# A two-block transformer on one core: norms inside the projections, stores on another queue, an output weight split earlier

## The chip, the core and the metric

The kernel runs on one core of a Trainium2 chip. The metric is device time in microseconds (us). The engines are TensorE (PE, with its weight loads as PEld), VectorE (DVE), ScalarE (ACT), GpSimd (POOL) and SyncE (SP), which only issues DMAs here. DMAs are issued from the queues of SP, ACT and POOL.

## What is computed

Two transformer blocks in fp32 on 1024 tokens of width 1024. Block 1 is one layer: a modulated norm, a projection to 2208 columns, two kinds of attention, an out-projection with a gate, a mixture of experts and a closing norm:

```python
h = rms_norm(x, g_mix[l]) * (1.0 + sc_a) + sh_a
proj = jnp.einsum('bsd,dc->bsc', h, w_in[l])
...
x = x + gt_a * mixed
h2 = rms_norm(x, g_ffn[l]) * (1.0 + sc_m) + sh_m
x = x + gt_m * expert_choice_ffn(h2, w_router[l], b_router[l], w_gate[l], w_up[l], w_down[l])
return rms_norm(x, g_final)
```

Block 2 has two layers, with 256 context tokens beside the 1024. Each norms and modulates both, projects them to 3584 columns, runs a differential attention (its weight `lam` comes of four small vectors), a grouped one and one over a neighbourhood, each gated by `silu`, and adds the gated out-projection. Only the first layer updates the context:

```python
h = rms_norm_2(x, norm_g[l]) * (1 + sc[:, None]) + sh[:, None]
hc = rms_norm_2(ctx, norm_g[l]) * (1 + sc_c) + sh_c
... = split_proj(h @ w_in[l])
y = jnp.concatenate([ya, yb, yn], axis=-1) @ w_out[l]
x = x + gt[:, None] * y
```

## The kernel before

The program is a chain of stages. Each is a block of its own, in which the five engines run their own lists of instructions and meet by semaphores; the block ends when all engines have arrived. Order within an engine is the order in which its list is written, and so it is for the DMAs of a queue.

A token tile is 128 tokens: 8 tiles of x (`x_sb`, 1024 columns each) and 2 of the context (`ctx_sb`). A product in fp32 is made of three passes over a high and a low part: the high part is a copy (ACT), the low part the difference (DVE or POOL).

The stages, with their places in the profiled span: modulation and angles to 91; `stage_norm` (L360) to 116; `stage_product` (L470, products L509) to 321; heads to 472; attention of block 1 (`am`, `stage_attention`, L981) to 935; out-projection (`stage_out`, L1245) to 1044; router, choice and experts to 1792; `stage_close1` (L1810), the closing norm, to 1822; then two layers of norm, `stage_project2` (products L1977, its block ends at L1926), attention (`aa`) and `stage_out`: 1823 to 3123 and 3124 to 4302.

`stage_norm` has the sums of squares from the stage before. For each tile DVE scales a copy `xn` (L429), PE transposes it in eight pieces into PSUM (`n_ps`, L455), and DVE and ACT take four pieces each, multiply and add the modulation's columns (L436, L407) and write `hT`. In block 2 SP stores x and context to DRAM (`x_d`, `ctx_d`) there, whole; the out-projection reads them back later, while `x_sb` serves as space for the high part. `stage_close1` loads x by tiles, sums the squares (ACT, L1845), normalises in place (DVE, L1872) and sums again.

`stage_project2` takes column tiles of 512 in the order `COLUMN_TILES`, the ten token tiles of each; the second half of one column tile alternates with the first half of the next. A step is 24 products. Tiles 0, 2, 4 and half of 5 are queries and keys ("QK"): ACT squares, DVE norms and rotates, PE transposes, POOL splits them (L172, L174) and stores both parts to `z_d` (L2118). The rest is raw: ACT copies it to one of two buffers and POOL stores it to `proj` (L2111). Weights go through three buffers; ACT and POOL split them (L2123), DVE the first (L2042). Results stand in four PSUM banks.

`stage_attention` works by pairs of heads; two operand slots are loaded by SP, one ahead. A finished tile is stored by POOL (L1228) from a ring of four. `stage_out` splits its weight at its start (ACT L1305, DVE L1334), and in block 2 loads the lambda vectors first (L2145) and works out lambda (L2149 to L2158). Its first transposes are L1280, its products L1296. The last one stores the result by POOL (L2204).

Of the kernel before, what the change touches and what calls it, by code (L numbers as in the profile page):

```python
# [26 lines left out]
F32 = mybir.dt.float32  # L27
# [7 lines left out]
P = 128  # L35
D = 1024
# [39 lines left out]
COLUMN_TILES = (1, 0, 3, 2, 6, 4, 5)  # L76
# [59 lines left out]
def _build(nc, a, k, out, ctx):  # L136
# [223 lines left out]
    def stage_norm(name, sources, g_row, hT, copies=(), ahead=None):  # L360
# [4 lines left out]
        kept = sem(f"{name}_kept")  # L365
        load, gcol, sq_in, sq_out = sem(f"{name}_ld"), sem(f"{name}_g"), sem(f"{name}_var"), sem(f"{name}_root")
        xn_full = sem(f"{name}_xn")
        t_full, a_free, v_free = sem(f"{name}_t"), sem(f"{name}_afree"), sem(f"{name}_vfree")
        n_src = len(sources)
        with nc.sbuf_tensor(f"{name}_cols", [P, 3 * n_src, KC], F32) as cols, \  # L370
                nc.sbuf_tensor(f"{name}_rt", [P, 16], F32) as rt, \
                nc.sbuf_tensor(f"{name}_r", [P, 16], F32) as r, \
                nc.sbuf_tensor(f"{name}_tmp", [P, 16], F32) as tmp, \
                nc.sbuf_tensor(f"{name}_xnb", [P, 2, D], F32) as xn, \
                nc.psum_tensor(f"{name}_ps", [P, 2, KC, P], F32) as ps, nc.Block() as block:
            total = sum(s[1] for s in sources)

            @block.sync
            def _(sp):
                with nc.allow_non_contiguous_dma(reason="1024 gains, one a row"):  # L380
                    for i, (_, _, row, sc, sh) in enumerate(sources):
                        sp.dma_start(cols[:, 3 * i, :], columns(g_row)).then_inc(load, 16)
                        sp.dma_start(cols[:, 3 * i + 1, :], columns(mod_d[row:row + 1, sc:sc + D])).then_inc(load, 16)
                        sp.dma_start(cols[:, 3 * i + 2, :], columns(mod_d[row:row + 1, sh:sh + D])).then_inc(load, 16)
                if ahead is not None:
                    ahead(sp)
                for dst, src in copies:
                    sp.dma_start(dst.rearrange("(t p) d -> p t d", p=P), src[:, :].rearrange("p (t d) -> p t d", d=D))\
                        .then_inc(kept, 16)
                sp.wait_ge(load, 48 * n_src)  # L390
                if copies:
                    sp.wait_ge(kept, 16 * len(copies))

            @block.scalar
            def _(act):
                act.wait_ge(sq_in, 1)
                scalar.activation(rt[:, 0:total], squares[:, 0:total], ACT.Sqrt)
                act.drain().then_inc(sq_out, 1)

                at = 0  # L400
                for i, (_, tiles, *_) in enumerate(sources):
                    if i == 0:
                        act.wait_ge(gcol, 1)
                    for t in range(tiles):
                        act.wait_ge(t_full, at + 1)
                        for c in range(KC // 2, KC):
                            scalar.activation(hT[:, c, at * P:(at + 1) * P], ps[:, at % 2, c, :], ACT.Identity,  # L407
                                              scale=cols[:, 3 * i + 1, c:c + 1], bias=cols[:, 3 * i + 2, c:c + 1])
                        act.drain().then_inc(a_free, 1)
                        at += 1  # L410

            @block.vector
            def _(dve):
                vector.tensor_scalar(squares[:, 0:total], squares[:, 0:total], 1.0 / D, EPS, ALU.mult, ALU.add)
                rstd(dve, sq_in, sq_out, squares[:, 0:total], rt[:, 0:total], r[:, 0:total], tmp[:, 0:total], 1)
                dve.wait_ge(load, 48 * n_src)
                for i in range(n_src):

                    vector.scalar_tensor_tensor(cols[:, 3 * i + 1, :], cols[:, 3 * i + 1, :], 1.0,
                                                cols[:, 3 * i, :], ALU.add, ALU.mult)  # L420
                dve.drain().then_inc(gcol, 1)

                tiles_of = [(i, src, t) for i, (src, tiles, *_) in enumerate(sources) for t in range(tiles)]

                def scaled(at):
                    i, src, t = tiles_of[at]
                    if at >= 2:
                        dve.wait_ge(t_full, at - 1)
                    vector.tensor_scalar(xn[:, at % 2, :], src[:, t * D:(t + 1) * D], r[:, at:at + 1], None, ALU.mult)  # L429
                    dve.drain().then_inc(xn_full, 1)  # L430

                def modulated(at):
                    i = tiles_of[at][0]
                    dve.wait_ge(t_full, at + 1)
                    for c in range(KC // 2):
# [6 lines left out]
                for at in range(total):  # L442
                    if at + 1 < total:
                        scaled(at + 1)
# [1953 lines left out]
```

## Time and profile before

| | us |
|---|---|
| runs | 4307.77, 4303.00, 4307.61; median 4307.61 |
| profiled execution | 4303.49 |
| its span | 4301.7 |
| mean granted TensorE clock | 0.921 of full speed |
| busy: PE, PEld | 3607.9, 2975.7 |
| busy: DVE, ACT, POOL | 2565.4, 2070.9, 1025.2 |

Span and busy times are those of one execution. A timeline row says when an instruction began, how long it took, its engine and line, what it wrote and read, and in brackets how long the engine stood idle ahead of it and what ended that. "q" behind an engine's name is its sequencer: issuing DMAs, or a DRAIN, in which an engine waits at the end of a block until its own work is done.

### The profile page before, as it was taken

The numbers are of one execution on the slowest core, as the hardware profiler recorded it, in microseconds if no ns is written. First come the engines' busy times: TensorE is split into PE (matmuls) and PEld (weight loads), VectorE is DVE, ScalarE is ACT, GpSimd is POOL, SyncE is SP. The second block draws the span as 40 slices with busy tenths as digits, with TensorE's granted clock in tenths as the row PEclk, the third lists the DMA queues.
The fourth block names the chain that finished last, engine by engine and source line by source line (L and its number), as shares of the span: only waits on it lengthen the run. The fifth ranks groups of instructions, "written<-read, shape, count | busy, mean of one in ns | idle before, by whom it ended". The sixth has DMA issues, their size and how long they took to land. (4 is left out here: it accounts for less than half of the span.)

```text
span 4301.7 us, 68958 instructions
## 1 busy us (share of the span) xinstructions
PE 3607.9 (84%) x24823; PEld 2975.7 (69%) x24823; DVE 2565.4 (60%) x4482; ACT 2070.9 (48%) x3653; POOL 1025.2 (24%) x964
## 2 busy tenths in 40 slices
PE   3997699988579999589995999974979996999748
PEld 3994487766468888468884778753768875788637
DVE  1205365543677888457645777655558755777654
ACT  1315456751057777542223666654442224766542
POOL 0212100000036656225551000000025560000002
PEclk8998899998689999789997999987989997999989
DMA  7127733313969999433326324431233326244413
GB/s 274 57 85 229 211 79 79 80 38 114 362 255 390 397 396 396 155 141 111 106 76 184 73 59 92 88 64 62 67 134 110 113 79 176 61 91 91 92 47 95
DMA packets 329465, 624.68 MB, mean 145 GB/s; under 512 B 118692, under 2 KB 174916, under 8 KB 328100
## 3 DMA queue, kind: packets, MB, share of 16 engines
q1 hardware_dynamic: 290272, 502.07, 36.7%
q0 software_dynamic: 35040, 104.50, 8.0%
q10 hardware_dynamic: 3812, 13.69, 1.0%
q8 instruction: 198, 3.24, 0.3%
q14 instruction: 143, 1.17, 0.1%
HBM read 486.20 MB, written 133.97 MB: 144 GB/s over the span
## 5 line engine op out<-in xcount | busy, mean ns | idle before, releaser
L1207 ACT ACTIVATE aa_prob<-aa_ps,aa_nm 128x256 f32<-128x256 f32 (+2 forms) x680 | 474.1, 697 | 281.1 <-DVEq L1158 242.5
L1078 PE MATMUL aa_ps<-aa_op 128*128 128x512 f32 (+2 forms) x1408 | 376.4, 381 | 194.8 <-DVEq L1166 126.3
L1157 DVE TENSOR_REDUCE aa_nm<-aa_ps 128x1 f32<-128x1280 f32 (+1 forms) x252 | 346.1, 1373 | 200.7 <-PE aa_ps L1078 188.3
L1078 PEld LDWEIGHTS aa_ps<-aa_op 128*128 128x128 f32 x1408 | 237.2, 194 | 314.9 <-issue 156.2
L1977 PE MATMUL pr_ps<-pr_wH,hT_part 128*128 128x512 f32 (+1 forms) x1120 | 428.7, 383 | 0.0
L1729 ACT ACTIVATE ex_high<-ex_ring 128x2048 fp32r<-128x2048 f32 x192 | 368.7, 1920 | 97.9 <-PE ex_pg L1705 40.1
L1775 DVE TENSOR_TENSOR ex_ring_part<-ex_ring,ex_high 128x2048 fp32r<-128x2048 f32 x144 | 373.8, 2596 | 51.5 <-ACTq L1730 39.8
L1108 PE MATMUL aa_po<-aa_pT,aa_op 128*64 128x128 f32 x5552 | 389.9, 283 | 0.0
L1089 PE MATMUL aa_ps<-ident,aa_prob 128*128 128x128 f32 x2776 | 378.5, 280 | 6.3 <-ACTq L1211 6.2
L1977 PE MATMUL pr_ps<-pr_wH,x_sb_part 128*128 128x512 f32 x896 | 359.4, 401 | 19.9 <-DVEq L2053 19.9
L1977 PE MATMUL pr_ps<-pr_ws_part,x_sb_part 128*128 128x512 f32 x896 | 353.1, 394 | 0.0
L1108 PEld LDWEIGHTS aa_po<-aa_pT,aa_op 128*64 128x64 f32 x5552 | 301.5, 139 | 59.5 <-issue 45.0
L1089 PEld LDWEIGHTS aa_ps<-ident,aa_prob 128*128 128x128 f32 x2776 | 326.5, 145 | 16.5 <-ACTq L1211 10.0
L1670 POOL TENSOR_TENSOR ex_ring_part<-ex_ring,ex_high 128x2048 fp32r<-128x2048 f32 x48 | 239.9, 4998 | 217.6 <-ACTq L1730 217.6
L1165 DVE COPY aa_pT<-aa_ps 128x768 f32<-128x768 f32 (+1 forms) x320 | 255.3, 798 | 47.1 <-PE aa_ps L1089 10.8
L1195 ACT ACTIVATE aa_pT<-aa_ps 128x512 f32<-128x512 f32 (+2 forms) x360 | 193.9, 539 | 144.4 <-PE aa_ps L1089 133.1
L1977 PEld LDWEIGHTS pr_ps<-pr_wH,hT_part 128*128 128x128 f32 x1120 | 211.4, 189 | 44.8
L1296 PE MATMUL o_ps<-o_wH,o_yT 128*128 128x512 f32 x832 | 231.4, 396 | 0.0
L1078 PE MATMUL am_ps<-am_op 96*128 96x512 f32 (+1 forms) x640 | 184.8, 419 | 36.6 <-DMA am_op<-k_mla 30.2
L1977 PEld LDWEIGHTS pr_ps<-pr_wH,x_sb_part 128*128 128x128 f32 x896 | 169.5, 189 | 56.0 <-DVEq L2048 20.6
L1228 POOL DMA_DIRECT2D att<-aa_o x108 | 58.4, 541 | 628.4 <-DVEq L1146 627.0
L1977 PEld LDWEIGHTS pr_ps<-pr_ws_part,x_sb_part 128*128 128x128 f32 x896 | 169.7, 189 | 34.1
(300 smaller groups left out, 7158.3 us busy)
## 6 DMA issues: line engine op xcount, KB each, us to landing
ex_ring<-in_w_gate SPq DMA_DIRECT2D x64, 1024.0 KB, 10.2
ex_ring<-in_w_up SPq DMA_DIRECT2D x64, 1024.0 KB, 8.7
ex_ring<-in_w_down SPq DMA_DIRECT2D x64, 1024.0 KB, 8.5
aa_op<-z_d SPq DMA_DIRECT2D x120, 320.0 KB, 9.4
z_d<-pr_zT POOLq DMA_DIRECT2D x120, 256.0 KB, 3.1
pr_ws<-in_w_in SPq DMA_DIRECT2D x14, 2048.0 KB, 9.1
mod_w<-in_w_ada SPq DMA_DIRECT2D x10, 2048.0 KB, 13.8
rt_mw<-in_w_ada SPq DMA_DIRECT2D x8, 2048.0 KB, 16.9
```

The costliest lines, as they stand in the source:

```text
L1078: mm = tensor.matmul(ps[:, base[h] + at:base[h] + at + m], q.bitcast(F32R), kk.bitcast(F32R), start=i == 0, stop=i == len(ab) - 1)
L1089: mm = tensor.transpose(ps[:, cols], prob[:, cols], ident[:, :])
L1108: mm = tensor.matmul(po[j * dv:(j + 1) * dv, 0:P], v[:, key, j * dv:(j + 1) * dv], pT[:, m % 2, j, at:at + P], start=c == 0, stop=c == len ...
L1157: vector.tensor_reduce(most, scores[:, 0:g_.count[t]], AX.X, ALU.max, negate=True)
L1165: vector.tensor_copy(pT[:, g // 2 % 2, j, c0:c1], ps[:, base[g] + c0:base[g] + c1])
L1195: scalar.activation(pT[:, g // 2 % 2, j, c0:c1], ps[:, base[g] + c0:base[g] + c1], ACT.Copy)
L1207: scalar.activation(prob[:, base[h] + c0:base[h] + c1], ps[:, base[h] + c0:base[h] + c1], ACT.Exp, bias=nm[:, h % 4:h % 4 + 1], scale=-1.0 ...
L1296: mm = tensor.matmul(ps[:, t % 2, cols], yT[:, t % 2, part, c, :].bitcast(F32R), w[:, c, cols].bitcast(F32R), start=c == 0 and i == 0, sto ...
L1670: pool.tensor_tensor(w_part[:, c % SL].bitcast(F32R), w_sb[:, c % SL], wH[:, c % HL], ALU.subtract)\
L1729: scalar.activation(wH[:, c % HL].bitcast(F32R), w_sb[:, c % SL], ACT.Copy)
L1775: vector.tensor_tensor(w_part[:, c % SL].bitcast(F32R), w_sb[:, c % SL], wH[:, c % HL], ALU.subtract)
L1977: mm = tensor.matmul(ps[:, g % 4, c0:c1], x.bitcast(F32R), w[:, i % WS, kk, c0:c1].bitcast(F32R), start=kk == 0 and m == 0, stop=kk == KC ...
```

## The change

- **Norms.** `stage_norm` is gone. A class `Opening` does its work inside the first column tile of `stage_product` and of `stage_project2`: PE transposes tile t+1 (`pe_turn`) ahead of the products of tile t, ACT and DVE modulate it, then high and low parts follow. In block 2 a tile is scaled in place, so DVE waits for that tile's own store to `x_d` (`kept[t]`). Columns are loaded on ACT's queue.
- **Closing norm of block 1.** `stage_close1` is gone. In the first layer the same class does it by groups of tiles, (0), (1), (2), (3, 4), (5, 6), (7), between the steps: sums on ACT, root, Newton and normalisation on DVE, sums again, root again.
- **Weights of the projections.** The first comes in four pieces and its low part is made by POOL; the second and third are asked for after the stores of x.
- **Queue of the stores.** Attention's tiles (ring of six in place of four), `proj`, `z_d` and the result are stored from SP's queue, in its list between the loads.
- **Column tiles.** Tile 6, all raw, changes places with tile 5, so it is the last.
- **Output weight.** It is loaded at the third tile of the attention, and POOL makes both its parts during the last pair of heads, the high one in the operand slot that is free then. Lambda is worked out in the attention, at its 40th slot and after.
- **Out-projection.** SP loads tiles 0 and 1 ahead of the gates.

```diff
-COLUMN_TILES = (1, 0, 3, 2, 6, 4, 5)
+COLUMN_TILES = (1, 0, 3, 2, 5, 4, 6)
...
-    def stage_norm(name, sources, g_row, hT, copies=(), ahead=None):
...
+    class Opening:
...
+            self.groups = [(0, 1), (1, 2), (2, 3), (3, 5), (5, 7), (7, ST)] if close else []
...
+        def keep_tile(self, sp, at):
+            i, _, t = self.tiles_of[at]
+            if self.close and i == 0:
+                sp.wait_ge(self.normed, at + 1)
+            sp.dma_start(self.keep[i][t * P:(t + 1) * P, :], self.tile(at)).then_inc(self.kept[at], 16)
...
+        def act_group(self, act, what, g):
+            t0, t1 = self.groups[g]
+            if what == "close":
+                self.act_sums(act, t0, t1, self.ss, self.xl)
+                self.act_root(act, t0, t1, self.ss)
+            else:
+                act.wait_ge(self.normed, t1)
+                self.act_sums(act, t0, t1, squares)
+                self.act_root(act, t0, t1, squares)
...
+        def dve_scale(self, dve, at):
+            if self.keep:
+                dve.wait_ge(self.kept[at], 16)
...
+        def pe_turn(self, pe, at):
+            pe.wait_ge(self.xn_full, at + 1)
+            if at:
+                pe.wait_ge(self.a_out, at)
+                pe.wait_ge(self.v_out, at)
+            for c in range(KC):
+                mm = tensor.transpose(self.ps[:, c, :], self.scaled(at)[:, c * P:(c + 1) * P], ident[:, :])
+            mm.then_inc(self.t_full, 1)
...
+                    g_, p, t, _ = steps[2 * m]
+                    sp.wait_ge(od, m + 1)
+                    sp.dma_start(g_.addr(p)[3][t * P:(t + 1) * P, :], o[:, m % OR]).then_inc(st[m % OR], 16)
...
             def _(pool):
-                for m in range(M):
-                    g_, p, t, _ = steps[2 * m]
-                    pool.wait_ge(od, m + 1)
-                    pool.dma_start(g_.addr(p)[3][t * P:(t + 1) * P, :], o[:, m % OR]).then_inc(st[m % OR], 16)
...
+                pool.wait_ge(w_in, 16)
+                pool.wait_ge(pv, unit_end[-2])
+                for c in range(KC):
+                    pool.tensor_copy(wH[:, c, :].bitcast(F32R), w_sb[:, c, :]).then_inc(w_split, 1)
+                    pool.wait_ge(w_split, 2 * c + 1)
+                    pool.tensor_tensor(w_part[:, c, :].bitcast(F32R), w_sb[:, c, :], wH[:, c, :], ALU.subtract)\
+                        .then_inc(w_split, 1)
...
+                        if i == 0 and t + 1 < ST2:
+                            op.pe_turn(pe, t + 1)
...
+                        if places[g][0] == 0 and t + 1 < ST2:
+                            op.act_modulate(act, t + 1)
+                            features(t + 1)
+                            op.act_ahead(act, t + 1)
                         act.wait_ge(mm_done, g + 1)
```

The orders of the engines show it at three places. On DVE, in the first layer's norm and projection, the norm's scaling into `n_xnb` and the modulation from `n_ps` alternated, for each tile. Before:

```order
L419 SCALAR_TENSOR_TENSOR n_cols<-n_cols 128x8 x2
L429 TENSOR_SCALAR n_xnb<-x_sb,n_r 128x1024 x2
L436 TENSOR_SCALAR hT<-n_ps,n_cols 128x128 x4
L429 TENSOR_SCALAR n_xnb<-x_sb,n_r 128x1024
L436 TENSOR_SCALAR hT<-n_ps,n_cols 128x128 x4
```

After, from the modulation of tile 2 on (`pr_nps` is the transposed tile, `pr_nss` the closing norm's sums, `pr_z` holds its gains):

```order
L536 TENSOR_SCALAR hT<-pr_nps,pr_cols 128x128 x4
L2158 TENSOR_TENSOR hT_part<-hT,x_sb_part 128x8x128
L472 TENSOR_SCALAR pr_nss<-pr_nss 128x2
L349 RECIPROCAL pr_nr<-pr_nrt 128x2
L351 TENSOR_TENSOR pr_ntm<-pr_nr 128x2
L353 TENSOR_TENSOR pr_ntm<-pr_ntm,pr_nss 128x2
L355 TENSOR_SCALAR pr_ntm<-pr_ntm 128x2
L357 TENSOR_TENSOR pr_nr<-pr_nr,pr_ntm 128x2
L485 SCALAR_TENSOR_TENSOR x_sb<-x_sb,pr_nr,pr_z 128x1024 x2
L472 TENSOR_SCALAR squares<-squares 128x2
```

The low part and the closing norm of tiles 3 and 4 now stand between two modulations. On SP, at the end of the first layer's attention and the start of its out-projection. Before:

```order
L1053 DMA aa_op<-proj 128x10x64 x2
L981 UNCONDITIONAL_BRANCH
L1260 UNCONDITIONAL_BRANCH
L2145 DMA o_lv<-in_lambda_q_2 128x32 x2
L2145 DMA o_lv<-in_lambda_k_2 128x32 x2
L2146 DMA o_sg<-in_diff_subln 128x64
L2168 DMA o_maps<-maps_d 128x512
L2169 DMA o_y<-att 128x768
```

After:

```order
L1181 DMA aa_op<-proj 128x10x64 x2
L1193 DMA att<-aa_o 128x128 x21
L1113 UNCONDITIONAL_BRANCH
L1400 UNCONDITIONAL_BRANCH
L2257 DMA o_maps<-maps_d 128x512
L2258 DMA o_y<-att 128x768
L2260 DMA o_gin<-proj 128x256
```

The stores came to the front of the block's end, and the lambda loads are gone from the start of the next. On POOL, in the same attention. Before:

```order
L2118 DMA z_d<-pr_zT 128x2x128 x2
L1926 UNCONDITIONAL_BRANCH
L1223 UNCONDITIONAL_BRANCH
L1228 DMA maps_d<-aa_o 128x128 x40
L1228 DMA att<-aa_o 128x128 x60
L981 UNCONDITIONAL_BRANCH
```

After:

```order
L172 CAST pr_zT<-pr_zT 128x512
L174 TENSOR_TENSOR pr_zT<-pr_zT 128x512
L1984 UNCONDITIONAL_BRANCH
L1369 UNCONDITIONAL_BRANCH
L1374 CAST aa_op<-w_out 128x1024
L1376 TENSOR_TENSOR w_out_part<-w_out,aa_op 128x1024
```

Stores have left the queue, and copies and differences of the output weight have come, eight of each.

## Rows read from the trace of the kernel before

**Rows 1.** The page, part 1: busy time, share of the span, instructions.

```profile
PE 3607.9 (84%) x24823; PEld 2975.7 (69%) x24823; DVE 2565.4 (60%) x4482; ACT 2070.9 (48%) x3653; POOL 1025.2 (24%) x964
```

**Rows 2.** POOL's instructions at three lines: nanoseconds least, median, most; first and last start.

```profile
L981 POOLq DRAIN  x3: 5274/6581/8214, 929.7 to 4152.9; - x3
...
L1245 POOLq DRAIN  x3: 34/46/5269, 935.2 to 4296.2; - x3
...
L1926 POOLq DRAIN  x2: 3808/3808/3808, 2283.0 to 3557.4; - x2
```

**Rows 3.** Timeline (columns: start us, us) at the end of block 1's attention.

```profile
935.26 0.33 SPq L2266 DMA_DIRECT2D o_y<-att  x1
...
940.59 1.97 PE L1280 MATMUL o_tp<-ident,o_y 128*128 128x128 f32 x8 [13.88 <-DVEq L159]
```

**Rows 4.** Timeline at the ends of block 2's attentions, the first layer and the second.

```profile
2949.19 0.47 PE L1117 MATMUL aa_pf<-ident,aa_oT 128*128 128x128 f32 x1 [0.40 <-ACTq L1189]
...
2961.09 0.83 SPq L2145 DMA_DIRECT2D o_lv<-in_lambda_q  x2
...
2974.44 0.23 DVE L2149 TENSOR_TENSOR o_lp<-o_lv 128x64 f32<-128x64 f32 x1 [1.22 <-DMA o_g<-mod_d]
...
2983.01 1.97 PE L1280 MATMUL o_tp<-ident,o_y 128*128 128x128 f32 x8 [33.35 <-DVEq L1346]
...
4180.14 1.12 PE L1280 MATMUL o_tp<-ident,o_y 128*128 128x128 f32 x4 [30.26 <-DVEq L1346]
```

**Rows 5.** Timeline at the end of the first layer's projection.

```profile
2266.08 0.40 PE L1977 MATMUL pr_ps<-pr_wH,hT_part 128*128 128x512 f32 x1
...
2287.04 3.60 SPq L1051 DMA_DIRECT2D aa_op<-z_d  x8
```

**Rows 6.** Timeline of PE at the first instruction after four stops, and of one tile's transposes.

```profile
120.05 0.64 PE L509 MATMUL p_ps<-p_wH,p_hH 128*128 128x368 f32 x1 [5.46 <-DVEq L555]
...
1830.05 0.47 PE L455 MATMUL n_ps<-ident,n_xnb 128*128 128x128 f32 x1 [49.54 <-DVEq L430]
...
1834.39 1.09 PE L455 MATMUL n_ps<-ident,n_xnb 128*128 128x128 f32 x8 [0.66 <-DVEq L430]
...
1863.58 0.77 PE L1977 MATMUL pr_ps<-pr_wH,x_sb_part 128*128 128x512 f32 x1 [10.66 <-DVEq L2053]
...
3163.36 0.76 PE L1977 MATMUL pr_ps<-pr_wH,x_sb_part 128*128 128x512 f32 x1 [9.22 <-DVEq L2053]
```

**Rows 7.** Windows of block 1's product: busy time (count) by engine, granted clock, DMA.

```profile
120.10:125.60 5.50, 5.50 (x23) 5.50 (x24) 5.02 (x5) 5.00 (x6) 0.00 (x0) 0.67 0.01 3
...
126.00:313.00 187.00, 187.00 (x1124) 187.00 (x1124) 19.80 (x28) 31.01 (x47) 40.17 (x25) 1.00 0.22 73
```

**Rows 8.** Groups by line, shapes apart: busy us, mean ns, idle before.

```profile
L518 ACT ACTIVATE p_hH<-hT 128x1024 fp32r<-128x1024 f32 x8 | 8.5, 1060 | 1.1 <-PEq L375 0.4
...
L548 DVE TENSOR_TENSOR hT_part<-hT,p_hH 128x1024 fp32r<-128x1024 f32 x8 | 11.2, 1399 | 2.4 <-ACTq L519 1.6
...
L571 POOL TENSOR_TENSOR p_ws_part<-p_ws,p_wH 128x736 fp32r<-128x736 f32 x20 | 35.5, 1773 | 233.3 <-ACTq L526 233.3
...
L1845 ACT ACTIVATE cl_sqr<-x_sb 128x1024 f32<-128x1024 f32 x16 | 16.9, 1057 | 4.6 <-DMA x_sb<-x_d 3.5
...
L1872 DVE SCALAR_TENSOR_TENSOR x_sb<-x_sb,cl_r,cl_gf 128x1024 f32<-128x1024 f32 x8 | 10.3, 1285 | 0.9
```

**Rows 9.** Timeline near the end of the first layer's projection: POOL and DVE side by side.

```profile
2264.10 0.74 POOL L174 TENSOR_TENSOR pr_zT<-pr_zT 128x256 fp32r<-128x256 f32 x1
...
2264.11 0.74 DVE L357 TENSOR_TENSOR pr_r<-pr_r,pr_tm 128x4 f32<-128x4 f32 x1
```

**Rows 10.** DMA issues, us to landing: the page, then 1943 to 1953 us alone.

```profile
proj<-pr_raw POOLq DMA_DIRECT2D x54, 256.0 KB, 2.3
...
proj<-pr_raw POOLq DMA_DIRECT2D x1, 256.0 KB, 6.5
...
pr_ws<-in_w_in SPq DMA_DIRECT2D x1, 2048.0 KB, 9.0
```

More of the change, by code:

```diff
@@ L358, in newton @@
         dve.drain()
-    def stage_norm(name, sources, g_row, hT, copies=(), ahead=None):
[L365 to L435, printed above, removed]
-                        vector.tensor_scalar(hT[:, c, at * P:(at + 1) * P], ps[:, at % 2, c, :],
-                                             cols[:, 3 * i + 1, c:c + 1], cols[:, 3 * i + 2, c:c + 1],
-                                             ALU.mult, ALU.add)
-                    dve.drain().then_inc(v_free, 1)
-                scaled(0)
-                for at in range(total):
-                    if at + 1 < total:
-                        scaled(at + 1)
-                    modulated(at)
-            @block.tensor
-            def _(pe):
-                for at in range(total):
-                    pe.wait_ge(xn_full, at + 1)
-                    if at >= 2:
-                        pe.wait_ge(a_free, at - 1)
-                        pe.wait_ge(v_free, at - 1)
-                    for c in range(KC):
-                        mm = tensor.transpose(ps[:, at % 2, c, :], xn[:, at % 2, c * P:(c + 1) * P], ident[:, :])
-                    mm.then_inc(t_full, 1)
@@ L490, in _ @@
             def _(sp):
+                for i in range(NP_):
+                    ahead(sp, 0, i)
+                ahead(sp, 1)
                 for n in range(2, tiles):
@@ L530, in _ @@
                     weights_high(0, i)
-                for t in range(1, nt):
-                    features(t)
                 for n in range(tiles):
@@ L544, in _, with low @@
             def _(dve):
-                for t in range(nt):
+                def low(t):
                     tok = slice(t * P, (t + 1) * P)
@@ L1362, in _ @@
                         dve.drain().then_inc(summed, 1)
-            if store:
-                @block.gpsimd
-                def _(pool):
-                    for t in range(nt):
-                        pool.wait_ge(summed, t + 1)
-                        store(pool, t, stored)
-                    pool.wait_ge(stored, 16 * TC * nt)
     def stage_router(affT):
@@ L1876, in stage_project2 @@
-    def stage_project2(l, hT, hT_part, ring, last):
+    def stage_project2(l, hT, hT_part, ring, ahead, opening, last):
         n = f"pr{l}"
@@ L2009, in _ @@
                     weights_high(0, kk)
-                for t in range(1, ST2):
-                    features(t)
                 for g in range(len(steps) + LAG + 1):
```

571 lines of the change are left out of this document (365 added, 206 removed).

## The prediction

> **What bounds the kernel now.** I read the page's first part, then the PE side of the timeline at each change of stage, then the DRAIN rows of POOL at the ends of the blocks, then the groups by line for what the new places will hold.
>
> TensorE is busy 84% of the span [rows 1], so the kernel is bound by TensorE except where it stands still, and the change aims at nothing but these stops. The profiled execution took 4303.5 us, of which 4301.7 is the span; the sum below is made against it. The median of the three runs shown is 4.1 higher, so I put the forecast between the two. Two runs of this kernel can be told apart by about 0.2%, 8.6 us.
>
> The stops are of four kinds. **Ends of blocks**: every stage is a block that ends when all engines have arrived, and POOL's own DRAIN there takes 5.3 to 8.2 us after an attention, 3.8 after a projection and 5.3 at the very end [rows 2]. **Starts of the out-projections**: after the last attention product of the first layer at 2949.7, TensorE idles 33.35 us, of which 8.2 are the DRAIN and 21.9 lie between the stage's first issue at 2961.1 and the first transpose at 2983.0 [rows 4]; in the second layer 30.26, in block 1 13.9 [rows 3, 4]. **Tails of the projections**: the last product ends at 2266.5, the next block begins at 2287.0 [rows 5]. **Norms**: 49.54 us before the first norm of block 2, 10.66 and 9.22 between a norm and its projection, 5.46 in block 1 [rows 6].
>
> **The change, part by part.**
>
> *DRAINs.* The attentions, the second layers' projections and the last out-projection lose all their POOL stores, so POOL has nothing to drain. What stands at the end instead is SP's wait for the last store to land, which POOL had too, ahead of its DRAIN. Gain: 5.27 + 8.21 + 6.58 for the attentions, 5.27 at the end, 2 x 3.81 for the projections = **33.0 us**. The DRAIN is not a constant price for a store (3.81 follows 120 stores, 5.27 follows 64), so I use the rows singly. If some part remains on another engine, the least is 0.
>
> *Out-projections.* The split of the output weight and the lambda set-up are gone from their starts, and tile 0's loads come first. In the first layer 21.9 us become: about 5.8 for the loads to land, and of the 8.57 us from the first lambda product to the transposes all but about 1.45 of lambda itself [rows 4], together 12.9: gain 9.0. In the second layer the same 12.9 stands against about 20.5 (30.26 of idle less the DRAIN and some 3 of the end): 7.6. The wait of the second tile behind the first's gate (about 10 us of idle) is in both kernels. In block 1 the first transposes come at 940.59, 5.3 after the block's first issue at 935.26 [rows 3]; there is only a load to wait for, so about 1.7 there and 1.5 in the first product, which ran behind the split: 3.2. Sum **19.8 us**.
>
> *Tails.* Tile 6, which goes out raw, now comes last in place of tile 5, half of which has to be normed, rotated, turned, split and stored behind the last product. Behind the last product come an eviction (0.4), an issue (0.6), the landing (2.3 [rows 10]) and the barrier, 4.5 us with the margins in place of 20.6. Less the DRAIN counted above: 12.3 each, **24.6 us** in two layers. What covers tile 5's work is ten steps of tile 6, over 50 us.
>
> *First product (block 1).* Before, step 0 of 24 products began at 120.05 and needed 5.5 us at a granted clock of 0.67; the other 1124 took 187.0 at 1.00 [rows 7], 4.0 a step, so step 7 ended at 154. After, tile 0 alone is normed first; POOL then splits four pieces at 1.77 each [rows 8], so step 0 ends near 109.5; each next tile costs a turn of eight transposes, about 1 us (1.09 [rows 6]), beside its 4.0; the chain of modulation (1.6), features (1.06) and low part (1.40) [rows 8] is 4.1. At 5.0 a step, step 7 ends at 144.5. Of these 9.4 I take **8 us** (2 to 12), since the low part is here beside POOL's splits.
>
> *Second layer's opening (layer 1).* Step 0 ended near 3170, 6.5 us after its start [rows 6]. After: the store of tile 0 must land before it is scaled in place, then turn, modulation, features, eight POOL pieces of 1.3 (the 1.77 at 512 columns for 736): 3146. That is 23 gained; nine turns give 9 back, and ACT, whose next job is the second weight, waits for it behind 9 MB of stores and loads, with step 1's eviction queued behind: another 10. **4 us** (0 to 12).
>
> *First layer's opening with block 1's close.* Step 0 ended near 1870. After, about 10 us of context sums, columns and the second tile's sums and 30 of tile 0's own chain follow the block's start at 1793: 1833, so 37 gained. Turns give 9 back. Then the close works by groups in a ping-pong of ACT and DVE: for two tiles four square-sums of 1.06 + 0.19, two normalisations of 1.29 [rows 8], two roots and Newton steps of about 2.2, some 12 us, and a tile can only be scaled in place when its store has landed. A step covers 5.5 of it. I put the stops at 5, 15, 10 and 1.5 for the last four groups, the third and fourth tile's highest, since their stores stand behind the second weight, and 1 for the clock after them. With the stops' 31.5 and the clock's 1 that gives **a loss of 4 us** (a gain of 10 to a loss of 15).
>
> The last stores' issues are as many on SP as they were on POOL; I count nothing there beyond the DRAIN.
>
> *Added.* The split on POOL is eight copies and eight subtractions of 128x1024, about 33 us of POOL in a last pair of some 50, off the path by itself. But DVE stands still beside it: the product of 128x4 at 2264.11 took 0.74 us, exactly as POOL's subtraction beside it [rows 9]. The Trainium skill ("SBUF — State Buffer", section "SBUF: two separate sides") calls the port pair of DVE and GpSimd an exclusive lock that is held for a whole instruction, against a DVE operation with two SBUF inputs; the trace's 0.74 and 0.74 agree. If each of the eight subtractions (about 2.5 by the 1.77 for 736 columns) held DVE once, that would be 20 us in each attention, of which TensorE sees what the ring of tiles doesn't take up. Bounds 0 and 20 for each of three; nearest is the small end, since few DVE operations there read SBUF twice: 2 each, **6 us**.
>
> Stores on SP's queue share it with the loads. In a projection ACT waits for the store before last, DVE behind ACT. With the weight load under way a raw store on POOL's own queue took 6.5 us for the usual 2.3 [rows 10]. On SP's queue it may wait for the load's remainder: at most the load's own 9.0 [rows 10] for each of eight loads, 72, of which a step of 5.5 us covers most. I take **3 us** (0 to 28, at 3.5 a load).
>
> **Sum:** 33.0 + 19.8 + 24.6 + 8 + 4 - 4 - 6 - 3 = 76.4. 4303.5 - 76.4 = 4227; on the median's scale 4231. Forecast **4229 us**.
>
> **Rivals.**
>
> *Openings cost more.* The groups of the close don't run in the shade of steps but stop TensorE for their whole 12 us each, and the turns and the second weight's wait take what block 1 and layer 1 gain: 18 + 8 + 4 = 30 us, 4259. For it: 49.54 us of idle [rows 6] are a chain of ACT and DVE that the change doesn't shorten, only spreads. Against: tile 0's product waits for one tile's chain and no longer for eight.
>
> *Openings hide well.* The close's 31.5 us of stops stay in the shade, the second weight comes in time (12) and block 1 gets 4 more: 48 us better, 4181.
>
> *Stops return elsewhere.* POOL's DRAINs vanish and the wait for the landing of SP's queue, which now holds loads and stores, takes their place: 33 us lost, 4262. For it: each block also waited for landings before. Against: 935.26 is just when POOL's DRAIN ends [rows 2, 3].
>
> *Stores in line behind loads.* Each ring served in order, eight loads of 9 us: 69 us more than I took, 4298, no change. The Trainium skill ("DMA: Bandwidth & Descriptors", section "Queues, rings and completion order") gives SP's queue one row of rings, and has each DMA engine take the rows that have work in turn, packet by packet; a store in the load's own row gets no turn of its own. That speaks against the move; by it the time would be those 4298. The 6.5 for 2.3 [rows 10] shows the sharing with a row of its own, and no run here shows the other.
>
> *The clock, slower than before.* TensorE's first step after the norm ran at 0.67 granted, the rest at 1.00 [rows 7]. If the products of the first columns, broken up by turns and waits, all stay at 1.2 GHz, each takes twice its time: 8 x 4.0 + 2 x 10 x 5.5 = 142 us more, 4371. It decides from 54% of them on, where the 76 are eaten. Against: between turns there are whole steps of 4 to 5.5 us of products.
>
> **How the numbers follow.** Forecast 0.47; openings cost more 0.25; hide well 0.07; stops return 0.08; stores in line 0.05; the clock 0.08. Faster by over 0.2%: 0.47 + 0.25 + 0.07 + 0.08 = 0.87; same 0.05; slower 0.08. The range takes in the forecast with its bounds, the costlier openings and the returning stops, 0.80: 4190 to 4280.
>
> **What would show it.** Right: POOL's DRAINs at the ends of attentions under 0.1 us; the block after a projection 4 to 6 us after its last product; first transposes of the second layers' out-projections 13 us after their first issue; step 7 of the first product near 144; steps of layer 0's first column with two stops of 10 to 15. Wrong: SP's last wait as long as the DRAINs were; products of 128x512 at 0.4 us in the first columns; ACT's evictions in the projections waiting for stores; DVE's short operations in the last pairs at 1 us and more.

## The result, and the profile after

The changed kernel takes **4276.24 us** (median, 4274.80 to 4284.15) beside 4305.56 us before it: ratio **0.9936** [0.9919, 0.9953]. It is faster, by 29 us and not by the 76 of the forecast. The time lies in the range; the size is wrong, and 47 us are to be found. The profiled execution is the one of 4284.15 us (span 4282.3, mean granted clock 0.923), 8 us above the median, so single stages below may be a few us long.

The page of after, part 1, answers [rows 1]; POOL's instructions at the ends of the attentions (L1113) and of the projections (L1984), in nanoseconds least, median, most, answer [rows 2]:

```profile
PE 3620.2 (85%) x24823; PEld 2978.7 (70%) x24823; DVE 2488.6 (58%) x4498; ACT 2047.5 (48%) x3639; POOL 806.1 (19%) x484
...
L1113 POOLq DRAIN  x3: 34/34/34, 909.0 to 4128.4; - x3
...
L1984 POOLq DRAIN  x2: 34/34/34, 2275.5 to 3546.8; - x2
```

TensorE does the same number of products; POOL has half as many instructions, and its DRAINs are gone. The timeline of after at the starts of the three out-projections and at the end of layer 0's projection answers [rows 3 to 5]:

```profile
935.06 1.97 PE L1423 MATMUL o_tp<-ident,o_y 128*128 128x128 f32 x8 [6.64 <-DVEq L159]
...
2288.34 0.40 PE L2086 MATMUL pr_ps<-pr_wH,hT_part 128*128 128x512 f32 x1
2291.91 3.58 SPq L1179 DMA_DIRECT2D aa_op<-z_d  x8
2306.91 2.50 PE L1222 MATMUL aa_ps<-aa_op 128*128 128x512 f32 x6 [18.17 <-DMA aa_op<-z_d]
...
2961.69 0.32 SPq L2257 DMA_DIRECT2D o_maps<-maps_d  x1
...
2973.78 1.97 PE L1423 MATMUL o_tp<-ident,o_y 128*128 128x128 f32 x8 [14.89 <-DVEq L1467]
...
4163.85 1.97 PE L1423 MATMUL o_tp<-ident,o_y 128*128 128x128 f32 x8 [14.82 <-DVEq L1467]
```

The idle times ahead of the out-projections went from 13.88, 33.35 and 30.26 us to 6.64, 14.89 and 14.82. The block behind a projection begins 3.2 us after the last product (2288.74 to 2291.91), where it took 20.6 before [rows 5]. All that works. The loss is at the starts of the projections. PE there (columns as before: start, length, engine, line, tiles, idle before and what ended it):

```profile
107.06 1.97 PE L546 MATMUL p_nps<-ident,p_xnb 128*128 128x128 f32 x8 [9.20 <-DVEq L530]
...
1827.90 1.97 PE L546 MATMUL pr_nps<-ident,x_sb 128*128 128x128 f32 x8 [49.04 <-DVEq L530]
...
3118.70 1.97 PE L546 MATMUL pr_nps<-ident,x_sb 128*128 128x128 f32 x8 [8.80 <-DVEq L530]
3150.91 1.97 PE L546 MATMUL pr_nps<-ident,x_sb 128*128 128x128 f32 x8 [30.24 <-DVEq L530]
3153.74 0.76 PE L2086 MATMUL pr_ps<-pr_wH,x_sb_part 128*128 128x512 f32 x1 [0.86 <-POOL pr_ws_part L2230]
```

In layer 1 tile 0 is turned at 3118.70, and then TensorE stands still for 30 us before tile 1. In layer 0 the first tile comes no sooner than before, after 49.04 us of idle for 49.54 [rows 6]. ACT and DVE at the same places say why:

```profile
1798.71 13.82 ACTq L398 DMA_DIRECT2D pr_cols<-mod_d  x2
...
1814.05 1.06 ACT L423 ACTIVATE hT<-ctx_sb 128x1024 f32<-128x1024 f32 x1 [50.51 <-issue]
...
3115.67 0.40 ACTq L398 DMA_DIRECT2D pr_cols<-in_norm_g  x1
3116.10 3.62 ACTq L398 DMA_DIRECT2D pr_cols<-mod_d  x2
3119.75 1.99 ACTq L398 DMA_DIRECT2D pr_cols<-in_norm_g  x1
3121.77 14.56 ACTq L398 DMA_DIRECT2D pr_cols<-mod_d  x2
...
3148.22 0.24 DVE L493 SCALAR_TENSOR_TENSOR pr_cols<-pr_cols 128x8 f32<-128x8 f32 x2 [29.60 <-DMA pr_cols<-mod_d]
```

These are the loads of the modulation's columns and the norm's gains: six loads of 4 KB in a layer. The change put them on ACT's queue. Their issue alone holds ACT for 20.6 us in layer 1, and the last lands at 3148.2, 32.5 us after the first was issued; tile 0 waits for them. In layer 0 ACT can't begin its first sum of squares until 1814.05, since it is issuing until then. Before, the same six loads stood first on SP's queue in the norm's stage, and they were in use 5.9 us after the first was issued:

```profile
3124.18 0.38 SPq L382 DMA_DIRECT2D n_cols<-in_norm_g  x1
...
3130.07 0.25 DVE L419 SCALAR_TENSOR_TENSOR n_cols<-n_cols 128x8 f32<-128x8 f32 x2 [4.12 <-DMA n_cols<-mod_d]
```

What they meet there is in the DMA view of after, from 3115 to 3149 us and then from 3125 to 3132 us alone (queue: packets, MB, share of the time of 16 DMA engines; q1 is SP's, q10 is ACT's):

```profile
q1 hardware_dynamic: 6052, 10.76, 89.4%
q10 hardware_dynamic: 6240, 0.02, 11.1%
```

```profile
q1 hardware_dynamic: 850, 2.76, 99.0%
q10 hardware_dynamic: 850, 0.00, 7.3%
```

A column is written element by element, so 0.02 MB are 6240 packets, and beside them SP's queue moved 6052 packets of weights and stored tiles. While SP's queue is full, the two pass one for one: 850 and 850 here, 1233 and 1234 in layer 0 from 1800 to 1810 us. Where it isn't full, more of ACT's pass: 2338 beside 962 from 3118 to 3125 us. In the whole stretch a packet of q1 holds a DMA engine 80 ns (89.4% of 16 x 34 us, by 6052) and one of q10 9.7 ns. An estimate from this: 390 packets of q10 for each engine, each with one of q1 ahead of it, take 35 us, near the 32.5 that the loads took. The Trainium skill ("DMA: Bandwidth & Descriptors", section "Queues, rings and completion order") says that a DMA engine goes round the rows which have work, packet by packet; the 850 and 850 agree with it. The prediction used this very rule against the stores and not for the columns.

### The profile page after: what moved, and what is told of

It is laid out like the page before. It is cut to its first block and busy times, and to the rows that moved or that the text cites. A ratio compares the mean times of both kernels' runs of the same rounds, so it can differ in the third digit from the quotient of the medians.

```text
span 4282.3 us, 69089 instructions
## 1 busy us (share of the span) xinstructions
PE 3620.2 (85%) x24823; PEld 2978.7 (70%) x24823; DVE 2488.6 (58%) x4498; ACT 2047.5 (48%) x3639; POOL 806.1 (19%) x484
## 5 line engine op out<-in xcount | busy, mean ns | idle before, releaser
L1374 POOL CAST aa_op<-w_out 128x1024 fp32r<-128x1024 f32 x16 | 16.6, 1039 | 1183.9 <-PE aa_po L1252 1183.9
L1222 PEld LDWEIGHTS am_ps<-am_op 96*128 96x128 f32 (+1 forms) x640 | 112.1, 191 | 80.7 <-DMA am_op<-k_mla 30.9
```

Source lines behind the costliest of these rows:

```text
L1222: mm = tensor.matmul(ps[:, base[h] + at:base[h] + at + m], q.bitcast(F32R), kk.bitcast(F32R), start=i == 0, stop=i == len(ab) - 1)
```

## Experiments

**Where the columns stand.** Theory: they crawl because bulk runs beside them. First, they are issued on SP, ahead of the bulk of its queue:

```diff
-                self.load_columns(act)
...
+                op.load_columns(sp)
                 for i in range(NP_):
                     ahead(sp, 0, i)
...
                     op.load_tile(sp, 0)
+                    op.load_columns(sp)
                     op.load_tile(sp, 1)
...
-                    for t in range(2):
-                        op.keep_tile(sp, t)
+                    op.keep_tile(sp, 0)
+                    op.load_columns(sp)
+                    op.keep_tile(sp, 1)
```

> One part undone: the modulation's columns are loaded on SP's queue again, ahead of the weights and stores, no longer on ACT's. In the changed kernel the modulation of tile 0 waited for these columns until 104.5 us, 1830 us and 3148 us, with ACT itself held for 13.8 and 14.6 us in issuing two of them. Theory (the columns crawl because they go beside megabytes on SP's queue): they land some 4 us after the block's start; about 8 us come back in block 1, 15 in layer 0 and 22 in layer 1, 4276 - 45 = 4231. Rival (the openings lose by their chains of ACT and DVE, the wait for columns only hides them): at most 10 us, 4266 or more.

Measured: 4249.89 us (4244.15 to 4250.25), ratio 0.9866 [0.985, 0.9883]. Some 26 us come back. The DMA view of layer 1's opening (KB each, median us to landing), after (3100 to 3160 us) and then with the columns on SP (3085 to 3140):

```profile
pr_cols<-mod_d ACTq DMA_DIRECT2D x4, 4.0 KB, 17.3
```

```profile
pr_cols<-mod_d SPq DMA_DIRECT2D x4, 4.0 KB, 2.8
```

By TensorE's times the product of block 1 ends at 305.1 in place of 314.1, and from the last product ahead to the last product of the projection it is 502.8 us in place of 509.9 (layer 0) and 426.8 in place of 444.9 (layer 1). The theory is right in kind, at some 60% of its size (26 of 45 us); in layer 1 the second step now takes 16.6 us where it took 8.1 after: ACT waits 7.1 us there for the second weight, a wait that doesn't show after. What is left shows in new waits of this kernel, DVE for tile 0's store and ACT for the second weight, both in layer 0:

```profile
1809.37 0.75 DVE L527 TENSOR_SCALAR x_sb<-x_sb,pr_nr 128x1024 f32<-128x1024 f32 x1 [11.02 <-DMA x_d<-x_sb]
...
1839.47 2.83 ACT L2117 ACTIVATE pr_wH<-pr_ws 128x512 fp32r<-128x512 f32 x4 [7.79 <-DMA pr_ws<-in_w_in]
```

**Queue or company?** The columns stay on ACT's queue, and SP's bulk waits until they have landed:

```diff
+                sp.wait_ge(op.load, 48)
...
+                    sp.wait_ge(op.load, 96)
```

> The columns stay on ACT's queue, but SP holds its weights and all but the first tile's load or store until they have landed. If the traffic beside them is what makes them crawl: ACT's issues take 0.4 to 0.8 us each in place of up to 14.6, and 25 to 40 us come back, 4236 to 4251, since the weights start later. If ACT's queue itself is slow for them: the issues stay long, the weights come later still, 4276 to 4295.

Measured: 4245.37 us (4244.37 to 4250.21), ratio 0.9863 [0.9846, 0.9879], as good as on SP. ACT and DVE in layer 1 of this kernel:

```profile
3096.58 1.76 ACTq L398 DMA_DIRECT2D pr_cols<-mod_d  x2
...
3100.42 0.24 DVE L493 SCALAR_TENSOR_TENSOR pr_cols<-pr_cols 128x8 f32<-128x8 f32 x2 [3.69 <-DMA pr_cols<-mod_d]
```

The same two issues that held ACT 14.56 us take 1.76, and DVE waits 3.69 in place of 29.60. So ACT's queue isn't slow; what costs is the traffic beside it.

**The order of SP's list.** On top of the columns on SP, its list follows what tile 0 and the first steps ask for:

```diff
                     op.load_tile(sp, 0)
-                    op.load_columns(sp)
+                    op.load_final(sp)
                     op.load_tile(sp, 1)
+                    op.load_columns(sp)
+                    op.load_tile(sp, 2)
                     for i in range(4):
                         ahead(sp, 0, i)
-                    for t in range(2, ST):
+                    for t in range(2):
+                        op.keep_tile(sp, t)
+                    for t in range(3, 5):
+                        op.load_tile(sp, t)
+                    ahead(sp, 1)
+                    for t in range(5, ST):
...
-                    for t in range(2, ST2):
+                    for t in range(2, 4):
                         op.keep_tile(sp, t)
+                    ahead(sp, 1)
+                    for t in range(4, ST2):
```

> The columns on SP as in the run that moved them there, and SP's list in the two projection openings put in the order in which tile 0's chain and the first steps ask: layer 0 loads x tile 0, the final scale, tile 1, the columns, tile 2, the first weight, stores tiles 0 and 1, loads tiles 3 and 4, the second weight, then the rest; layer 1 stores tile 0, reads the columns, stores tile 1, then the first weight, tiles 2 and 3, the second weight, then the rest. Theory (the queue's order is what is left of the loss): tile 0's wait for its own store in layer 0 (11.0 us) and the waits for the second weight (7.8 us in layer 0, 7.1 us in layer 1) go, together about 26 us, so 4224 us beside 4250. Rival (the chain of sums, roots and transposes of the tiles sets the openings, and a load that comes sooner only makes another wait longer): 4245 us or more, with the openings' lengths within 5 us of those of the run before it.

Measured: 4235.47 us (4232.42 to 4240.40), ratio 0.9842 [0.9826, 0.9859]: 14 of the 26 us, between the two. Layer 0 went from 502.8 to 489.1 us, layer 1 only from 426.8 to 425.5. PE in layer 0 of this kernel:

```profile
1802.27 1.97 PE L545 MATMUL pr_nps<-ident,x_sb 128*128 128x128 f32 x8 [34.18 <-DVEq L529]
...
1826.49 1.97 PE L545 MATMUL pr_nps<-ident,x_sb 128*128 128x128 f32 x8 [6.40 <-DVEq L529]
...
1843.13 1.97 PE L545 MATMUL pr_nps<-ident,x_sb 128*128 128x128 f32 x8 [7.67 <-DVEq L529]
...
1868.40 1.97 PE L545 MATMUL pr_nps<-ident,x_sb 128*128 128x128 f32 x8 [9.66 <-DVEq L529]
```

The first turn comes 34.18 us after the experts' last product, not 41.88 as with the columns on SP alone. The stops for the groups of the closing norm stay: 6.4, 7.7 and 9.7. In layer 1 ACT's wait of 7.1 us for the second weight shrinks to 1.5 at most, but another comes in its place, for a raw tile's store on SP's queue:

```profile
3126.72 0.60 ACT L2147 ACTIVATE pr_raw<-pr_ps 128x512 f32<-128x512 f32 x1 [7.03 <-DMA proj<-pr_raw]
```

**The closing norm apart.** As the last kernel, with `stage_close1` back as a stage of its own (SP's list in layer 0 is then the one of layer 1):

```diff
+        stage_close1()
...
-            close = None if l else (x_d, a["g_final"].rearrange("(o d) -> o d", o=1))
+            close = None
```

> As the run with the reordered openings, but the first block's closing norm is a stage of its own again, as before the change: SP loads the tiles there, ACT sums them, and layer 0's projection opening has only its own norm inside. Theory (the close inside costs about what it takes away): before the change the close stage and the projection's own norm together held TensorE for some 83 us at the start of the stage, and the opening after it had two stops of 5 and 10 us less, so within 8 us of the run with the reordered openings, between 4220 and 4235 us. Rival (the close inside is a plain gain of its own stage's 30 us): 4250 us or more. Rival on the other side (the close in the blocks' opening costs more than its stage did): 4215 us or less.

Measured: **4215.99 us** (4212.79 to 4224.55), ratio **0.98** [0.9782, 0.9817]. It is the fastest of all, 19 us below the kernel with the closing norm inside, a little below the theory's 4220 and at the edge of the rival on the other side. PE in layer 0:

```profile
1809.04 1.97 PE L545 MATMUL pr_nps<-ident,x_sb 128*128 128x128 f32 x8 [46.09 <-DVEq L529]
1815.42 1.97 PE L545 MATMUL pr_nps<-ident,x_sb 128*128 128x128 f32 x8 [4.41 <-DVEq L529]
...
1838.77 1.10 PE L545 MATMUL pr_nps<-ident,x_sb 128*128 128x128 f32 x8 [0.62 <-DVEq L529]
...
1854.41 1.97 PE L545 MATMUL pr_nps<-ident,x_sb 128*128 128x128 f32 x8 [2.61 <-DVEq L529]
```

The first turn is 11.9 us later (46.09 for 34.18), and for that the three stops of 6.4, 7.7 and 9.7 us shrink to none, 0.6 and 2.6. Layer 0 takes 479.1 us for 489.1. That is 10 of the 19; the rest is spread over stages that the two kernels share (3.8 from the router to the experts, 1.7 in layer 1's projection, and less), and is not ascribed here.

**Which column tile is last.** After, with the old order of tiles:

```diff
-COLUMN_TILES = (1, 0, 3, 2, 5, 4, 6)
+COLUMN_TILES = (1, 0, 3, 2, 6, 4, 5)
```

> One part undone: the column tiles go in their old order, with half of tile 5, which has to be normed, rotated and split, last. Theory (the raw tile last makes the tail short, and putting 5 beside 2 and 4 costs the steps something): the two tails return by 12.3 each, 7 come back in the steps: 4276 + 18 = 4294. Rival (the tails were mostly POOL's DRAIN and POOL's stores, which are gone anyway): at most 5 us more, 4281.

Measured: 4278.06 us (4275.72 to 4282.61), ratio 0.9934 [0.9917, 0.995], the same as after: the theory's 4294 is missed. The rival's bound of 4281 holds, but not its reason, since the tails do return. From the last product to the first product of the attention it is 27.5 and 26.7 us in place of 18.2 and 16.9, so the new order does gain 9 in each tail. But the projection of layer 1 takes 434.9 with the old order and 444.9 with the new, and of layer 0 508.8 and 509.9: it costs 11 there. In the traces 8 us of net gain are left for the new order, and the first layer's attention takes them back, 642.6 us here and 652.0 after, with the same instructions at another granted clock (0.98 and 0.94, below). The medians stand 2 apart, so whether the new order gains 2 us or 8 isn't settled. Where the new order costs is seen in layer 1 after, ACT and PE:

```profile
3425.28 0.20 ACT L2148 ACTIVATE pr_rt<-pr_ss 128x4 f32<-128x4 f32 x1 [4.72 <-DVEq L2190]
...
3426.34 0.63 ACT L2116 ACTIVATE pr_wH<-pr_ws 128x512 fp32r<-128x512 f32 x1
...
3429.73 0.79 PE L2086 MATMUL pr_ps<-pr_wH,x_sb_part 128*128 128x512 f32 x1 [3.91 <-POOL pr_ws_part L2241]
```

In the new order no raw tile stands between the tiles 2, 5 and 4, which are to be normed, and in layer 1 some context steps among them are short. DVE falls behind with the norming, ACT waits 4.72 us for it, the next weight's high part stands behind that on ACT, its low part on POOL behind the high part, and TensorE waits 3.91 us. Four steps in a row take 29.3 us, and 20.3 in the old order.

**The attentions' stores back on POOL.**

```diff
+                    pool.dma_start(g_.addr(p)[3][t * P:(t + 1) * P, :], o[:, m % OR]).then_inc(st[m % OR], 16)
...
-                    sp.dma_start(g_.addr(p)[3][t * P:(t + 1) * P, :], o[:, m % OR]).then_inc(st[m % OR], 16)
```

> One part undone: the attentions' stores are issued by POOL again, with the pieces of the output weight between them in the last pair. Theory (POOL's DRAIN at a block's end is paid for stores it has issued): 5.3, 8.2 and 6.6 us return at the three ends, 20 in all, 4296. Rival (SP's wait for its last store took the DRAIN's place, so it was not gained): within 4 us of 4276.

Measured: 4300.29 us (4295.88 to 4309.68), ratio 0.999 [0.9981, 1.0], 24 more than after. POOL at the attentions' ends, and PE at the start of layer 0's out-projection:

```profile
L1113 POOLq DRAIN  x3: 5279/6586/8219, 926.2 to 4160.9; - x3
...
2981.77 1.97 PE L1427 MATMUL o_tp<-ident,o_y 128*128 128x128 f32 x8 [23.83 <-DVEq L1471]
```

The DRAINs come back to within 6 ns of [rows 2], 20.1 us in all, and the idle times with them (14.0, 23.8 and 25.2 us, together 26.7 more than after). The rival, by which nothing would come back, falls. This part of the change brings the 20 us that it was counted at and 4 to 7 more; the edit also sets the pieces of the weight's split between the stores, and what that costs isn't parted from the stores here.

**The projections' stores back on POOL**, with the columns on SP:

```diff
-                            sp.dma_start(zv[x][:, ZC[c] // P:ZC[c] // P + nm_, t * P:(t + 1) * P], zT[:, q % ZR, x, 0:nm_, :])\
-                                .then_inc(zs[q % ZR], 16)
...
+                        pool.dma_start(proj2[t * P:(t + 1) * P, c * N + c0:c * N + c1], rb[:, i % RAW, c0:c1]).then_inc(rs[i % RAW], 16)
```

> The columns on SP, and in the projections alone the stores of the raw projections and of the transposed parts back on POOL's queue, the rest as after. Theory (a store on SP stands behind the weight's 2 MB loads only now and then): the two DRAINs of the projections come back, 3.8 us each, and some 2 to 4 us of steps that waited for a late store in layer 1 go, so 4252 to 4256 us beside 4250. Rival (stores in line behind the loads hold the buffers in every third step): the steps get shorter by more than the DRAINs take, 4240 us or less.

Measured: 4290.97 us (4288.15 to 4298.42), ratio 0.9971 [0.9961, 0.998]: 41 more than with these stores on SP, where the theory gave 2 to 6, and against the rival. POOL and PE in one step of layer 0:

```profile
2146.11 1.26 POOL L174 TENSOR_TENSOR pr_zT<-pr_zT 128x512 fp32r<-128x512 f32 x1
2147.91 1.51 POOL L2230 DMA_DIRECT2D z_d<-pr_zT  x2 [0.54 <-POOL pr_zT L174]
2149.44 1.27 POOL L2235 TENSOR_TENSOR pr_ws_part<-pr_ws,pr_wH 128x512 fp32r<-128x512 f32 x1
...
2150.76 0.79 PE L2069 MATMUL pr_ps<-pr_wH,x_sb_part 128*128 128x512 f32 x1 [8.71 <-POOL pr_ws_part L2235]
```

A pair of stores holds POOL for 2 us (0.54 of waiting for its own split, 1.51 of issuing), and the next weight's low part stands behind. PE waits 8.71 us for it in this step, which takes 16.2 us; with the stores on SP it takes 6.0. How much of the 8.71 is the stores' own and how much the chain of norming that they delay, the rows don't part. The DRAINs are 3.3 us each.

**The same, in the old order of tiles.**

```diff
-COLUMN_TILES = (1, 0, 3, 2, 5, 4, 6)
+COLUMN_TILES = (1, 0, 3, 2, 6, 4, 5)
```

> As the run with the projections' stores on POOL (4290.97 us), but the columns' tiles in the order of before, where tile 5 and not tile 6 comes last. In that run PE waits 8.7 us in one step of layer 0 for a low part of the weight that POOL makes behind its stores, in the steps in which the new order sets tile 5 between short ones. Theory (the new order and POOL's stores collide, and each alone is cheap): the steps' waits go and the tails lose the 9 to 10 us each that the order gave, so about 4250 + 8 for the two DRAINs + 20 for the tails - 10 for the steps of layer 1 = 4268 us, 4260 to 4275. Rival (stores on POOL hold the weight's split whatever the order): 4290 us or more, since the tails lose as well.

Measured: 4281.10 us (4277.88 to 4282.89), ratio 0.9952 [0.9936, 0.9969]. The step of 16.2 us is back at 5.9, as the theory has it, so order and queue do collide; but the time is 13 above its 4268, between the theory's range and the rival's 4290. PE's waits of this kernel (us in total, times, longest) at the start of layer 1's attention:

```profile
PE aa_ps L1221 <- DMA aa_op<-z_d: 30.2, 1, 30.2
```

The tails are 36.6 and 36.1 us from the last product, 18 to 19 above those with the columns on SP. The theory took the 9 that the order alone costs where the stores are on SP. The other half, 9 in each, comes with the stores' queue: 3.8 of DRAIN, and POOL's issues, 1.44 us for each pair, between the last splits. In the new order the stores' queue cost the tails only 4 and 5 us (22.0 and 21.6), so the two parts don't add up singly.

## Why the prediction was right or wrong

| term (with its DRAINs) | forecast | before to after | in the kernel with SP's list in order |
|---|---|---|---|
| starts of out-projections, end of the program | -45.1 | -47.0 | -46.5 |
| tails of the projections | -32.2 | -34.4 | -34.2 |
| block 1's first product | -8 | +0.1 | -9.2 |
| layer 0's opening with the close | +4 | +23.9 | +3.1 |
| layer 1's opening | -4 | +23.2 | +3.8 |
| DVE beside POOL's subtractions | +6 | +6.1 | +3.8 |

The measured columns are differences of TensorE's times between the profiled executions: idle times ahead of the out-projections and what follows the last product for the first line; last product of the projection to first product of the attention for the second; end of block 1's product for the third; last product ahead to last product of the projection for the openings; lengths of the three attentions for the last. They leave out the other stages, which are 9 us longer after and 8 longer in the kernel with SP's list in order: 3.6 and 4.2 from the first out-projection's end to the experts' end, 2.8 and 2.5 in the last out-projection itself, 2.1 and nothing from block 1's product to its attention. These aren't ascribed. The 3 us for stores on SP's queue have no line of their own; they would lie in the openings.

**Right**: the DRAINs and the starts of the out-projections, taken singly from their rows, to 2 us in 45. The first transposes come 12.1 us after the stage's first issue in both layers, where 12.9 was worked out. The tails, to 2 in 32, though not with the shares that were given: 12.3 in each were put to the order of tiles and 3.8 to the DRAIN; undone singly the order is worth 9 to 10 and the stores' queue, DRAIN included, 4 to 5, undone together 18 to 19. Two rivals fall: stops didn't return at the ends of the blocks (the block after a projection comes after 3.2 us), and products at the low clock stay inside the openings. From 1835 to 1905 us the granted clock is 0.73, from 1905 to 2285 it is 1.00. Still, a turn behind a stop takes 1.97 us and not the 1.09 of [rows 6], where 1 us was allowed in all.

**Wrong: the openings.** -8 + 4 - 4 were forecast, a gain of 8 us; measured is a loss of 47. The step that failed is the one that gave "about 10 us of context sums, columns and the second tile's sums" and, in block 1 and layer 1, none at all to the columns. Such a price fits the 5.9 us that they took before; the change set them on another queue beside 10.8 MB of weights and tiles, and there they take 32.5 us. The move was listed among the parts of the change and had no price in the sum. Undone, or with the bulk held, it gives back 26 to 31 of the 47 us between forecast and result; by TensorE's times with the columns on SP, 9 in block 1, 7 in layer 0 and 18 in layer 1. The rivals nearest in time were the returning stops (4262), which fell, and the costlier openings (4259). The second's mechanism, the closing norm's groups stopping TensorE for 12 us each, isn't what happened: the stops came at the forecast's size, and the 30 us of idle were the columns', in layer 1, which has no closing norm.

**Second, smaller:** "a tile can only be scaled in place when its store has landed" and ACT's wait for the second weight "behind 9 MB of stores and loads" were in the sum, but the order of SP's list that makes both longer was not worked through; mending it gives 14 more, nearly all of it in layer 0. With both mended the time is 4235, 6 above the forecast. Block 1's opening then stands at -9.2 for -8 and layer 0's at +3.1 for +4; step 7 of block 1's product, said to end at 144.5 us, ends at 152.0 after and at 145.1 with the columns on SP. So the mechanisms of the openings held, once their data came. The stops said for the close, 5, 15, 10 and 1.5 us, were 5.3, 14.7, 9.7 and 0.7 after.

**Third: the order of tiles** was counted as covered by "ten steps of tile 6". In layer 1, whose context steps are short, it costs 10 us of steps, and the same long steps stand in the kernel with the list in order, whose layer 1 is at +3.8: without these 10 it would be near -6, where -4 was said.

**Not foreseen, and larger than thought:** the move of the projections' stores off POOL is a gain of its own. The sum has 7.6 us of DRAINs gained and 3 lost on SP's ring for it. Put back, the stores cost 41 us with the new order and about 29 with the old (4281.1 beside some 4252, the old order's 4278.1 less the 26 of the columns; the latter kernel was not run). Undone together, the order of tiles and the stores' queue cost 31 us (4281.1 beside 4249.9), and the sum has 24.6 + 7.6 - 3 = 29 for the two: it was right for both at once, and its split between them wasn't. The order is worth 2 to 8 with the stores on SP, and on POOL's queue it loses 10 (4291.0 beside 4281.1). The rival of stores in line behind loads had the sign the wrong way round here. Its wait is real only where the openings are quicker: ACT waits for no raw store after, once (7.0 us) with SP's list in order, and twice (15.0 us together) in the fastest kernel.

**Closing norm:** the sum said that spreading it costs 4 us together with the norm. Apart, the norm's move gains layer 0 some 7 us against before (486.0 to 479.1, with the new order's 1 inside), and the closing norm's costs 10 of that again. The sum had one price for both, and so didn't show that one works against the other.

**Right by luck:** the 6 us for DVE beside POOL's pieces. The attentions differ by -0.5, +4.2 and +2.4 us, near 6 in sum, but the middle one moves by 9 with the clock alone. Taken singly, beside POOL's split in the last pairs of heads, DVE loses nothing in block 1's attention after and 1.1 and 1.7 us in block 2's, so by DVE's own times the term was about twice too large. Only its product of 128x2 is held, six times in 160, at most 0.73 us for a median of 0.16; before, none took over 0.164. And it is held beside POOL's copies, not the subtractions: each of the six ends 10 to 15 ns after the copy beside it.

```profile
2922.19 1.05 POOL L1374 CAST aa_op<-w_out 128x1024 fp32r<-128x1024 f32 x1
2922.56 0.69 DVE L1280 TENSOR_TENSOR aa_den<-aa_den 128x2 f32<-128x2 f32 x1
```

One slip changes nothing: if the 12 in the rival of openings that hide well is the upper bound of layer 1's term, 4 of it are in the forecast already, and its 48 us would be 44.

## What to carry to other kernels

A small load is priced by its packets and by what runs beside it, not by its bytes: before moving one, look up its packet count, and ask what the other queues hold in that moment. A part of a change that is listed but not priced is where the sum is open. And the parts of one change are worth trying singly: here another queue for the columns, another order of SP's loads and the closing norm outside the projection gave back 60 us that these parts had taken from what the others earned. Parts that share an engine are worth trying in pairs as well: undone singly, the order of tiles cost 2 to 8 us and the stores' queue 41, and both together 31.

## What the runs showed of the hardware

- With SP's queue full, packets of SP's and ACT's queues passed one for one, though they differ much in size: 850 of SP's, 2.76 MB in all, beside 850 of ACT's, 4 bytes each.
- Issues of DMAs can hold the engine that makes them: two loads of 4 KB held ACT for 14.56 us beside the bulk of another queue, and 1.76 without it.
- POOL's DRAIN at the end of a block depends on its stores and on the block, not on the rest of the program: 5.28, 6.59 and 8.22 us come back to within 6 ns in another kernel; in the projections it is 3.82 us with the old order of tiles and 3.32 with the new.
- The granted clock of the same instructions isn't the same from one kernel to the next. The first layer's attention, in windows (PE's granted clock is the third number from the end), after and then with the old order of tiles:

```profile
2900.00:2958.00 58.00, 43.08 (x330) 33.14 (x328) 34.53 (x122) 31.42 (x96) 26.82 (x16) 0.86 0.04 13
```

```profile
2900.00:2956.00 56.00, 36.63 (x327) 28.28 (x327) 34.70 (x122) 31.37 (x96) 26.77 (x16) 1.00 0.05 13
```

At its end TensorE had 0.86 of full speed in the one and 1.00 in the other; over the whole attention it had 0.94 and 0.98, and the attention took 652.0 and 642.6 us. A difference of 9 us in that stage doesn't by itself tell of a change.
